# A hybrid Mamba-2, RG-LRU and GeGLU block: statement order on TensorE, ScalarE and VectorE

**Profile.** The page is one execution under the profiler, slowest core; times in us unless marked ns, Lnnn a source line. Parts: engine busy times, 40 slices in busy tenths (PEclk is TensorE's granted clock), DMA queues, the critical chain, the costliest instruction groups (busy, mean ns, idle before and its releaser), DMA issues.

```text
span 1832.0 us, 26408 instructions; the slowest of 8 cores (1822.1 to 1832.0 us)
## 1 busy us (share of the span) xinstructions
PE 1471.8 (80%) x8652; PEld 776.9 (42%) x8786; DVE 1223.0 (67%) x1762; ACT 1117.3 (61%) x1979; POOL 196.7 (11%) x257
## 2 busy tenths in 40 slices
PE   3557476645888969899889798997979899788997
PEld 2233233222444537744445444443444444345443
DVE  2478777868569546755795685569658655975762
ACT  3477777876579346544892674479457436963641
POOL 5002010100000002300000132000003300000330
PEclk9777777777899989999999899999989999998998
DMA  9999999892222522334226333342534333234332
GB/s 234 198 143 105 139 108 139 97 109 52 87 91 72 176 101 102 129 139 184 93 70 207 115 138 138 138 161 77 167 125 145 132 145 131 93 134 165 138 141 89
DMA packets 79946, 235.87 MB, mean 129 GB/s; under 512 B 5442, under 2 KB 51778, under 8 KB 60356
## 3 DMA queue, kind: packets, MB, share of 16 engines
q1 hardware_dynamic: 31828, 195.09, 30.0%
q0 software_dynamic: 47984, 39.10, 20.0%
HBM read 259.63 MB, written 47.19 MB: 167 GB/s over the span
## 4 chain that ended last, share of the span: by engine, by line
PE 52%; DVE 19%; issue 13%; ACT 11%; DMA 3%; DVEq 0%; POOL 0%; ACTq 0%; POOLq 0%
PE ps_pair L391 31%; PE ps_pair L790 8%; ACT s_gen L980 6%; DVE s_gen L1538 5%; PE ps_pair L482 3%; DVE s_gen L1680 3%; DMA s_slot<-w_in 3%; PE ps_pair L738 3%; DVE s_h_tok L1538 2%; DVE s_MT L1535 2%; DVE s_ybuf L1535 2%; ACT s_ya_tok L980 1%; ACT L980 1%; PE ps_pair L624 1%; DVE s_ya_tok L1538 1%
## 5 line engine op out<-in xcount | busy, mean ns | idle before, releaser
L1538 DVE SCALAR_TENSOR_TENSOR s_gen<-ps_pair,s_cvec,s_gen 128x510 f32<-128x510 f32 (+3 forms) x690 | 465.7, 742 | 97.7 <-ACT s_edge L980 91.9
L391 PE MATMUL ps_pair<-s_regB,s_slot 128*128 128x512 bf16 (+2 forms) x1930 | 419.1, 374 | 26.7 <-DVE s_gen L1538 13.5
L391 PE MATMUL ps_pair<-s_hT,s_slot 128*128 128x512 bf16 (+2 forms) x1519 | 343.7, 380 | 38.0 <-DMA s_slot<-w_in 14.3
L980 ACT ACTIVATE s_gen<-ps_pair,s_cvec 128x512 f32<-128x512 f32 x294 | 211.9, 771 | 175.6 <-PE ps_pair L391 133.1
L391 PEld LDWEIGHTS ps_pair<-s_regB,s_slot 128*128 128x128 bf16 x1968 | 194.3, 100 | 239.6 <-issue 45.9
L391 PEld LDWEIGHTS ps_pair<-s_hT,s_slot 128*128 128x128 bf16 x1552 | 153.1, 102 | 214.0 <-issue 69.8
L2168 POOL TENSOR_TENSOR s_regA<-s_gen 128x512 bf16<-128x512 f32 x96 | 124.6, 1298 | 758.0 <-ACT s_gen L980 755.6
L790 PE MATMUL ps_pair<-s_slot,s_regA 128*128 128x512 bf16 x753 | 169.1, 381 | 3.7 <-POOL s_regA L2168 2.9
L980 ACT ACT_TABLE_LOAD x106 | 136.0, 1283 | 40.6 <-DMA s_x_tok<-x 10.4
L980 ACT ACTIVATE s_ya_tok<-ps_pair 128x512 bf16<-128x512 f32 (+2 forms) x49 | 36.4, 742 | 185.7 <-PE ps_pair L624 89.8
L980 ACT ACTIVATE s_gen<-s_gen 128x512 f32<-128x512 f32 (+1 forms) x160 | 129.4, 809 | 18.9 <-DVE s_gen L1538 13.4
(11 more groups left out here) (206 smaller groups left out, 2038.6 us busy)
## 6 DMA issues: line engine op xcount, KB each, us to landing
s_slot<-wscr SPq DMA_DIRECT2D x145, 1024.0 KB, 6.0
s_x_tok<-x SPq DMA_DIRECT2D x36, 512.0 KB, 11.0
wscr<-w_up POOLq DMA_DIRECT2D x12, 1024.0 KB, 66.4
out<-s_x_tok SPq DMA_DIRECT2D x16, 512.0 KB, 2.8
wscr<-w_down POOLq DMA_DIRECT2D x6, 1024.0 KB, 54.6
s_slot<-w_in POOLq DMA_DIRECT2D x4, 1024.0 KB, 53.6
wscr<-w_in POOLq DMA_DIRECT2D x4, 1024.0 KB, 88.2
wscr<-s_slot SPq DMA_DIRECT2D x4, 1024.0 KB, 10.3
```

The source lines that it names most:

```text
L391: mm = pe.do.matmul(out, w[:, kc, co:co + 128], act_T[:, kc, cs], start=(kc == 0), stop=(kc == 7))
L980: return act.do.activation(out=out, in_=in_, func=func, **kw)
L1538: return dve.do.scalar_tensor_tensor(out=out, in0=a, scalar=s, in1=b, op0=op0, op1=op1)
```

**Starting point.**

- time, median of 3: 1831.29 us (1830.29 to 1832.70)
- the profiled execution's own time: 1833.58 us
- its span, slowest core: 1832.0 us
- spans of the eight cores: 1822.1 to 1832.0 us
- busy: TensorE: 1471.8 us (80%)
- busy: VectorE: 1223.0 us (67%)
- busy: ScalarE: 1117.3 us (61%), of it 106 table loads, 136.0 us
- chain that ended last: PE 52%, DVE 19%, issue 13%, ACT 11%, DMA 3%
- granted TensorE clock, mean of the span: 0.913

**Task.**

```python
h = rmsnorm(x, mix_pre_norm)
u = h @ w_in                                  # 1024 x 6672
u_z, u_xbc, u_dt, u_ly, u_lx, u_g = jnp.split(u, list(IN_SPLITS), axis=-1)
y_a = ssd_mixer(u_z, u_xbc, u_dt, ...)        # conv4, SiLU, chunked SSD scan, gated RMSNorm
y_b = rglru_mixer(u_ly, u_lx, ...)            # conv4, block-diagonal gates, linear scan, GeLU gate
g = jax.nn.sigmoid(u_g.reshape(b, s, 2, D_MODEL) + gate_b)
merged = g[:, :, 0, :] * (y_a @ w_proj_ssm) + g[:, :, 1, :] * (y_b @ w_proj_lru)
x = x + rmsnorm(merged @ w_out, mix_post_norm)
h = rmsnorm(x, ffn_pre_norm)
up = causal_dwconv(h @ w_ffn_up, ffn_conv_w, ffn_conv_b)      # 3 taps, 6144 channels
f_gate, f_val = jnp.split(up, 2, axis=-1)
f = (jax.nn.gelu(f_gate, approximate=True) * f_val) @ w_ffn_down
x = x + rmsnorm(f, ffn_post_norm)
```

**Change tried.** The calls in the lists of TensorE, ScalarE and VectorE are put in another order at many places, by one to three places each: in the start, the S tiles, the H tile, the own tiles, the norms ahead of the feed-forward part, and the down projection. No operation, tile, buffer or weight is added or taken away, and each event keeps its waits, which are computed anew from the order. The edit, with little context and without the parts of the start on ScalarE and of the down projection of the first own tile (two of its three engines); `@@ -646 @@` is a hunk that begins at line 646:

```diff
@@ -646 @@
...
     lx_kept(ti, 1)
-    to_tokens(ti, 1, 5)
     to_tokens(ti, 2, 6)
...
     to_tokens(ti, 3, 4)
+    to_tokens(ti, 1, 5)
     norm_T(1, nx, 0, 4)
...
     ri(ti, 3)
+    xb_kept(nx, 0)
     state_in(ti, 0)
-    xb_kept(nx, 0)
     lx_kept(ti, 2)
+    xb_kept(nx, 1)
     dt_in(nx, 2)
-    xb_kept(nx, 1)
     xb_kept(nx, 2)
...
@@ -677 @@
...
 def halo_tile(ti):
     nx = ti + 1
+    b_tokens(ti, 7)
+    to_tokens(ti, 1, 5)
     sums(ti, 2)
     lx_kept(ti, 1)
-    b_tokens(ti, 7)
-    to_tokens(ti, 1, 5)
     to_tokens(ti, 3, 4)
...
     norm_T(1, nx, 0, 4)
+    ri(ti, 3)
     norm_T(1, nx, 1, 5)
...
     norm_T(1, nx, 3, 7)
-    ri(ti, 3)
     ri(ti, 2)
...
     y_diag(ti, 3)
-    ri(ti, 5)
     ri(ti, 4)
     state_in(ti, 1)
+    ri(ti, 5)
     xb_kept(nx, 1)
...
@@ -864 @@
...
     z_chunk(ti, 0, 0, zk0, zw0, 2)
+    z_chunk(ti, 1, 0, zk0, zw0, 3)
     lk, lw = weights(ti, "lx", 0)
     lx_pair(ti, 0, lw, 0)
-    z_chunk(ti, 1, 0, zk0, zw0, 3)
     z_chunk(ti, 2, 0, zk0, zw0, 2)
...
         first_front(ti)
-    to_tokens(ti, 0, ssd_at())
     zk1, zw1 = weights(ti, "z", 1)
...
     z_chunk(ti, 0, 1, zk1, zw1, 2)
+    to_tokens(ti, 0, ssd_at())
+    to_tokens(ti, 1, ssd_at())
     z_chunk(ti, 1, 1, zk1, zw1, 3)
-    to_tokens(ti, 1, ssd_at())
     z_chunk(ti, 2, 1, zk1, zw1, 2)
...
@@ -893 @@
...
     for r in range(3):
-        state_in(ti, r)
         if r == 1:
...
         tally.same(("w_free", lk), ("lx", ti, 2 * r + 2))
+        state_in(ti, r)
         front(ti, r + 1)
...
@@ -909 @@
...
         y_T(ti, r)
+        ri(ti, 2 * r + 3)
         ri(ti, 2 * r + 2)
-        ri(ti, 2 * r + 3)
         y_diag(ti, r + 1)
...
@@ -957 @@
...
     norm_T(1, 0, j, 4 + j)
+dt_in(0, 2)
 xb_kept(0, 0)
-dt_in(0, 2)
-xb_kept(0, 1)
 decays(0, 3)
 xb_kept(0, 2)
+xb_kept(0, 1)
 xb_kept(0, 3)
...
@@ -1235 @@
...
     dt_out(nx)
-    lx_in(ti, 3)
     if MODES[nx] == "H":
         dt_log(nx)
+    lx_in(ti, 3)
     decays_out(nx)
+    xb_out(nx, 2)
     lx_cast(ti, 3)
+    xb_in(nx, 3)
     xb_out(nx, 1)
-    xb_out(nx, 2)
-    xb_in(nx, 3)
     lru_gates(ti, 3)
...
     lx_in(nx, 0)
-    xb_in(nx, 5)
     xb_out(nx, 3)
     lx_cast(nx, 0)
+    xb_in(nx, 5)
     xb_out(nx, 4)
...
@@ -1259 @@
...
     norm_in(1, nx, 2)
+    norm_in(1, nx, 1)
     norm_in(1, nx, 3)
     norm_in(1, nx, 0)
-    norm_in(1, nx, 1)
     xs_out(ti, 3)
...
@@ -1270 @@
...
     lru_gates(ti, 1)
-    seg_exps(ti, 3)
     lru_exps(ti, 1)
     lx_in(ti, 2)
+    seg_exps(ti, 3)
     state_out(ti, 0)
...
     xb_in(nx, 0)
+    lx_in(ti, 3)
     xb_in(nx, 1)
-    lx_in(ti, 3)
     xb_out(nx, 0)
...
@@ -1289 @@
...
     dt_log(nx)
+    flag_state()
     xb_out(nx, 2)
     xb_in(nx, 4)
+    xb_in(nx, 5)
+    xb_out(nx, 5)
+    decays_out(nx)
     xb_out(nx, 3)
-    xb_in(nx, 5)
-    flag_state()
-    decays_out(nx)
-    xb_out(nx, 5)
     xb_out(nx, 4)
...
 def own_tile(ti):
@@ -1308 @@
...
     lx_in(ti, 0)
-    xs_out(ti, 0)
     if ti == F0:
...
     z_out(ti, 0, 1)
+    xs_out(ti, 0)
     z_out(ti, 1, 1)
-    xs_out(ti, 1)
     z_out(ti, 2, 1)
...
         y_r(ti - 1, 3)
+    xs_out(ti, 1)
+    if ti == F0:
         y_T_out(ti - 1, 3)
     lru_gates(ti, 0)
+    xs_out(ti, 2)
     xs_out(ti, 3)
-    xs_out(ti, 2)
     ly_out(ti, 0)
...
@@ -1333 @@
...
         if r < 3:
-            state_out(ti, r)
             seg_exps(ti, r + 1)
             lx_cast(ti, r + 1)
+            state_out(ti, r)
             ly_out(ti, r + 1)
...
             lru_gates(ti, r + 1)
-    gates_out(ti, 5)
     if ti == F0:
         ly2_out()
+    gates_out(ti, 5)
     gates_out(ti, 4)
     y_T_out(ti, 3)
-    gates_out(ti, 6)
+    if ti + 1 < NT:
+        state_out(ti, 3)
     gates_out(ti, 7)
...
         mg2_out()
-    if ti + 1 < NT:
-        state_out(ti, 3)
+    gates_out(ti, 6)
     if ti == F0:
...
@@ -1376 @@
...
     norm_in(2, ti, 0)
+    wo_out(ti, 2)
     norm_r(2, ti, (0,))
-    wo_out(ti, 2)
-    norm_in(2, ti, 1)
     wo_out(ti, 3)
     wo_r(ti, 2)
+    norm_in(2, ti, 1)
     norm_r(2, ti, (1,))
+    wo_r(ti, 3)
     norm_out(2, ti, 0)
-    wo_r(ti, 3)
     norm_in(2, ti, 2)
...
@@ -1474 @@
...
         xb_out(nx, 0)
+        xb_out(nx, 1)
         xb_in(nx, 2)
+        down_square(ti, 0, 3)
+        down_square(ti, 0, 0)
+        down_square(ti, 0, 2)
         down_square(ti, 0, 1)
-        down_square(ti, 0, 0)
-        down_square(ti, 0, 3)
-        down_square(ti, 0, 2)
+        xb_in(nx, 4)
         xb_out(nx, 2)
-        xb_out(nx, 1)
-        xb_in(nx, 4)
         xb_in(nx, 3)
-        xb_out(nx, 4)
         xb_in(nx, 5)
         xb_out(nx, 3)
+        seg_exps(nx, 0)
         xb_out(nx, 5)
-        seg_exps(nx, 0)
         down_square(ti, 1, *DOWN_J)
+        xb_out(nx, 4)
     act.wait_ge(*on("dn_s", ti))
...
@@ -1847 @@
...
     lru_b(ti, 0)
+    xs_decay(ti, 3)
     lx_conv(ti, 1)
-    lru_scan(ti, 0)
     xs_decay(ti, 1)
     xs_decay(ti, 2)
-    xs_decay(ti, 3)
+    lru_scan(ti, 0)
     norm_h(1, nx, 0)
...
     lru_keep(ti, 0)
+    state(ti, 0)
     lru_ix(ti, 1)
-    state(ti, 0)
     xb_conv(nx, 0)
...
@@ -1868 @@
...
     dt_a(nx)
-    lru_ix(ti, 2)
-    lru_b(ti, 2)
     if MODES[nx] == "H":
...
         dt_L(nx)
+    lru_ix(ti, 2)
+    lru_b(ti, 2)
     lx_conv(ti, 3)
...
     xb_conv(nx, 3)
+    lru_ix(ti, 3)
+    lru_keep(ti, 2)
     xb_conv(nx, 4)
-    lru_keep(ti, 2)
-    lru_ix(ti, 3)
     lru_b(ti, 3)
...
     lru_scan(ti, 3)
-    lru_keep(ti, 3)
     xb_conv(nx, 5)
     decays(nx)
+    lru_keep(ti, 3)
 
 def halo_tile(ti):
     nx = ti + 1
+    b_out(ti)
     split(ti)
     flag_s()
-    b_out(ti)
     lru_ix(ti, 0)
+    h2_copy()
     lru_b(ti, 0)
-    h2_copy()
     lx_conv(ti, 1)
...
     norm_h(1, nx, 0)
+    xs_decay(ti, 0)
     xs_decay(ti, 1)
     norm_h(1, nx, 1)
-    lru_keep(ti, 0)
-    xs_decay(ti, 0)
     xs_decay(ti, 2)
     norm_h(1, nx, 2)
+    lru_keep(ti, 0)
     norm_h(1, nx, 3)
...
     state(ti, 0)
+    cb_out(ti, 3)
     lru_ix(ti, 1)
-    cb_out(ti, 3)
     lru_b(ti, 1)
...
     mix_weights(ti, 3)
+    y_scale(ti, 3)
     lru_scan(ti, 1)
-    y_scale(ti, 3)
     y_sum(ti, 3)
...
@@ -1922 @@
...
     lru_scan(ti, 2)
-    flag_l()
-    lru_keep(ti, 2)
     xb_conv(nx, 1)
-    lru_ix(ti, 3)
     xb_conv(nx, 2)
...
     dt_c(nx)
+    lru_ix(ti, 3)
     lru_b(ti, 3)
-    dt_L(nx)
     xb_conv(nx, 3)
     xb_conv(nx, 4)
+    flag_l()
+    dt_L(nx)
+    lru_keep(ti, 2)
     xb_conv(nx, 5)
     split(nx)
+    decays(nx)
     lru_scan(ti, 3)
...
     flag_h()
-    decays(nx)
 
 def own_tile(ti):
...
@@ -1966 @@
...
         lru_scan(ti, r)
-        lru_keep(ti, r)
+        y_norm(ti, r)
         if r < 3:
             xs_decay(ti, r + 1)
-        y_norm(ti, r)
         if ti == F0 and r < 3:
...
             mg2_bias(r + 1)
+        lru_keep(ti, r)
         if r < 3:
...
@@ -2017 @@
...
     norm_h(2, ti, 1)
-    norm_h(2, ti, 2)
     norm_out(ti, 1)
     wo_x(ti, 3)
+    norm_h(2, ti, 2)
     norm_h(2, ti, 3)
...
@@ -2070 @@
...
     else:
         dt_a(nx)
+        dt_c(nx)
         xb_conv(nx, 0)
-        dt_c(nx)
         dt_L(nx)
...
         decays(nx)
+        down_w(ti, 0, 0)
         split(nx)
-        down_w(ti, 0, 0)
         down_w(ti, 0, 3)
...
@@ -2136 @@
...
 xb_conv(0, 0)
-decays(0)
-xb_conv(0, 1)
 xb_conv(0, 2)
 xb_conv(0, 3)
+xb_conv(0, 4)
+xb_conv(0, 5)
+decays(0)
 dve.wait_ge(*on("bd_in"))
 dve.do.tensor_copy(out=bd[:, :, :], in_=bdf).then_inc(*up("v_const", "bd"))
-xb_conv(0, 4)
-xb_conv(0, 5)
 lx_conv(0, 0)
+xb_conv(0, 1)
 for ti, mode in enumerate(MODES):
...
```

More of the change, by code:

```diff
@@ L835, in ffn_down @@
             down_block(ti, 0, 1)
+            sums(nx, 6)
             kx, wx = weights(nx, "xb", 0)
             xb_pair(nx, 2, wx)
-            sums(nx, 6)
             down_block(ti, 0, 2)
@@ L1447, in ffn_down @@
                 norm_out(1, nx, 3)
+                norm_out(1, nx, 1)
                 norm_out(1, nx, 0)
-                norm_out(1, nx, 1)
                 dt_out(nx)
                 xb_in(nx, 0)
+                down_square(ti, 0, 0)
+                dt_log(nx)
+                decays_out(nx)
                 down_square(ti, 0, 2)
-                down_square(ti, 0, 0)
                 down_square(ti, 0, 1)
-                dt_log(nx)
                 down_square(ti, 0, 3)
-                decays_out(nx)
                 xb_in(nx, 1)
+                xb_in(nx, 2)
                 xb_out(nx, 0)
-                xb_in(nx, 2)
+                xb_in(nx, 4)
+                xb_in(nx, 3)
                 xb_out(nx, 1)
-                xb_in(nx, 3)
                 xb_out(nx, 2)
-                xb_in(nx, 4)
+                xb_out(nx, 4)
                 xb_in(nx, 5)
+                down_square(ti, 1, *DOWN_J)
                 xb_out(nx, 3)
                 xb_out(nx, 5)
-                down_square(ti, 1, *DOWN_J)
-                xb_out(nx, 4)
             else:
@@ L1514, in act_program @@
         decays_out(0)
-        xb_out(0, 2)
         xb_in(0, 3)
         xb_out(0, 1)
+        xb_out(0, 2)
```

(2 more changed lines are left out.)

**Estimate beforehand.** No one engine bounds the kernel where order matters: warm-up engines hand work on, VectorE fills the chunk loop, TensorE the feed-forward part. Terms -6 + 3 - 4 = -7 us, +1 for unpriced parts, gave 1825.0 us, range 1812.0 to 1842.0.

**After the run.** Run time went down by 1.3%.

The changed kernel takes 1807.72 us (1806.28 to 1808.67) against 1831.01 us in the same comparison: 23.3 us less, ratio 0.987 (95% interval 0.9857 to 0.9883).

A forecast was written before the change was run, and what follows sets the result against it.

The forecast's parts named there:

- The first conv product ahead of the state product: Warm-up tiles: state update fills VectorE's idle time, ScalarE's exps come about 2 us earlier; three tiles, 6 us off.
- The H tile: Last warm-up tile: could not be priced; left at 0 with some loss, +1 us together with the start of an own tile.
- The chunk loop: Own tiles: VectorE is kept full, so its earlier norm gives nothing; later state copy and product just fit; counted as 0.
- The norms ahead of the feed-forward part: VectorE evicts chunk 1 before computing h of chunk 2; TensorE starts about 1.3 us sooner in three tiles, 4 us off.
- The start: First tile's preparation: the bd cast now follows the last conv, and ScalarE's read waits for it; about 3 us more.
- The way to slower: Chunk loop: later state copy and product push twelve rounds by 1 us each, +12 us, some 1840 us; slower had 0.25.
- The extra table loads: End of two tiles: two extra loads fall where TensorE has other work; counted as 0.

**Why the prediction was right on the direction and wrong on the size.**

The main cause of the 23.3 us is that in the warm-up tiles a ring of dependent work sets the pace, and the change takes other work out of it or fills its waits. The ring is the recurrence's conv on VectorE, cast on ScalarE, gate product on TensorE, tanh and exps on ScalarE, the read of the next product, and the next conv. With the new order of the three S tiles (the warm-up tiles ahead of the last one, the H tile) alone the kernel took 1821.4 us, 9.7 us less (ratio 0.9947). In the traces of the whole change 13.5 us are gained by the first conv of tile 4 (485.0 us for 498.5); the four chunk loops give 5.1 us, and the stretches behind them 4.1 us. About 1 of the 4.8 us that the second S tile gains goes with a higher granted clock (0.77 for 0.75, TensorE busy 57.9 us for 59.0 with the S tiles' order alone), the rest with shorter waits.

- **The first conv product ahead of the state product: right.** The forecast was 2 us in each of three tiles. With this move alone the kernel took 7.1 us less (0.9961); the step from the second to the third conv fell by 0.7 to 2.4 us. The two waits that the forecast named, 2.76 and 1.99 us in the kernel before, are 0.81 and 0.24 us with it.
- **The rest of the S tiles: missed.** The forecast had nothing for the other moves. They are worth 2.6 us, the difference of 9.7 and 7.1 us, whose intervals overlap. In tile 1 the same step of 33.1 us became 30.7 us with the product alone and 29.4 us with all. One of the four decays moved from behind the conv to ahead of it, so that the norms can begin sooner, at 0.6 us in the step before; that this move is what shortens the step is argued, it was not run alone. A SiLU with its table load, moved into an idle time of ScalarE, gave 1.8 us by itself (0.999, with 1.0001 as the upper bound), less than I then expected.
- **The H tile: missed, and with the wrong sign.** The forecast left it unpriced, with +1 us. Its trace could have been read: four exps of the segment sums, with a wait of 1.27 us for TensorE, stood between gates and exps of the recurrence, 5.6 us from one to the other. With the H tile's new order alone that is 2.3 us, and the step falls from 33.0 to 28.6 us. In the whole change the tile takes 137.2 us for 142.1, but with the S tiles' new order alone it already took 140.0 us, so some 2.7 of the 4.9 us are left for its own order. The kernel's time with that order alone did not show it (1.0001, 0.9976 to 1.0027), so the share in the 23.3 us is read from traces. By the ratios, the H tile and the norms together are about 6 us: the changed kernel without the new own tiles and with most of the old start kept 15.7 of 23.8 us, and the S tiles are 9.7 of these. The intervals are as wide as that difference, so it is a rough size.
- **The chunk loop: the step that failed.** The forecast was that VectorE is full there, so that an earlier norm gives nothing; it was put at 0 and gave 5.1 us in the traces. VectorE is full, but part of its fullness was waiting for itself. The keep read what the scan directly ahead of it wrote, and the scaling overwrote what the norm directly ahead of it read. The round before and after (VectorE, timeline of tile 6: scan, keep, decay, norm, scaling, and then scan, norm, decay, keep, scaling):

```profile
1254.06 2.45 DVE L1680 TENSOR_TENSOR_SCAN s_gen<-s_gen,s_lru_h 128x512 f32<-128x512 f32 x2
1256.61 0.17 DVE L1690 COPY s_lru_h<-s_gen 128x2 f32<-128x2 f32 x1
1256.69 1.22 DVE L1535 TENSOR_TENSOR s_xs_dec<-s_regA,s_dec 128x1024 bf16<-128x1024 bf16 x1
1257.82 1.41 DVE L1538 SCALAR_TENSOR_TENSOR s_ya_tok<-s_ybuf,s_stat,s_rowb 128x512 bf16<-128x512 f32 x2
1259.40 1.29 DVE L1535 TENSOR_TENSOR s_ybuf<-ps_pair,s_exb 128x512 f32<-128x512 f32 x2 [0.17 <-DVE s_ya_tok L1538]
```

```profile
1232.61 2.45 DVE L1681 TENSOR_TENSOR_SCAN s_gen<-s_gen,s_lru_h 128x512 f32<-128x512 f32 x2
1234.97 1.39 DVE L1539 SCALAR_TENSOR_TENSOR s_ya_tok<-s_ybuf,s_stat,s_rowb 128x512 bf16<-128x512 f32 x2
1236.28 1.23 DVE L1536 TENSOR_TENSOR s_xs_dec<-s_regA,s_dec 128x1024 bf16<-128x1024 bf16 x1
1237.41 0.17 DVE L1691 COPY s_lru_h<-s_gen 128x2 f32<-128x2 f32 x1
1237.48 1.29 DVE L1536 TENSOR_TENSOR s_ybuf<-ps_pair,s_exb 128x512 f32<-128x512 f32 x2
```

  From the scan to the scaling it is 5.34 us before and 4.87 us after, for the same four pieces of work: 0.47 us in a round, and 5.1 us over the four loops. With the norm, decay and keep in this order and nothing else changed, the loops took 5.4 us less, so the cause of the shorter rounds is shown. But this move alone left the kernel's time as it was (1.001): behind the first loop TensorE's busy time grew by 2.6 us for the same 1887 matmuls, at a clock of 0.95 for 0.97, and the stretches behind the loops took 6.2 us more in all. With the own tiles' whole new order and most of the start's, the kernel was even 5 us slower (1.0028, 1.0012 to 1.0043), with four cores at a clock of 0.81 for 113 to 130 us. In the whole change own tiles and start together are worth about 8 us (0.9914 without them, 0.987 with them). That the loops' gain stays there, and not alone, is measured; why the clock and the idle time behind the loops fall out better there is not settled.
- **The norms ahead of the feed-forward part: right in mechanism, about right in size.** The forecast was 1.3 us in each of three tiles, 4 us. The changed kernel takes 1.7 us less to TensorE's first product in tile 5; with the norms' order alone the three stretches take 2.9 us less in the trace, and five of seven runs lie at 1825.3 to 1826.7 us against 1831 us (the other two at 1837.5 us). The ratio over all of them (0.9988, 0.9964 to 1.0011) leaves it unclear.
- **The start: the wait is real, its price is not settled.** The forecast was +3 us, from a cast that ran while VectorE had nothing else. That reading was wrong on the slowest core: there the cast stood between two SSD convs with no idle time on either side, so moving it also frees 1.2 us ahead. The cast behind the last conv makes the step to the recurrence's first conv 7.27 us on every core, for 4.2 to 5.2 us on seven cores and 6.9 us on one. The new start also puts one SSD conv (4.2 us of VectorE) behind that first conv, which the forecast left out. With own tiles and most of the start in the new order, and nothing else, the first conv of tile 4 came about 3 us later; in the whole change, against the kernel without these, it did not (485.0 and 485.2 us).
- **The way to slower: it did not come.** The forecast's risk was a push of 1 us in each of twelve rounds through the later state copy and state product. The rounds are 21.35 to 21.5 us for 21.8 us with both moves in. The 1840 us given for it do not follow from the forecast's own terms either: 1825 and 12 are 1837 us.
- **The extra table loads: right.** Two came on top between the second and third chunk loop, two between the third and fourth, and these stretches got 2.8 us shorter.

The sum was short in three places: the chunk loops (forecast 0, in the traces -5.1), the H tile (forecast +1, in the traces -4.9, of which 2.1 come with the S tiles' order alone), and the other moves of the S tiles (forecast 0, by the runs 2.6 us off). The forecast's +3 for the start is a fourth place, as far as the traces show. The range was too narrow for a change in which many of the moved calls had no price.

**What to carry to other kernels.**

Where no engine is full, find the ring of dependent work that sets the period, by the steps between equal marks (here the first operation of each conv), and list what each in-order engine does between two members of the ring: each such call is a price to be put in the sum, also in the stretch that looks too tangled to read. On a full in-order engine look for instructions that wait for the one directly ahead of them; an independent one in between fills the wait, here 0.47 us in a round. A gain in a stretch that one engine does not bound can be lost in the next that TensorE fills, so time the whole, and read TensorE's busy time at equal matmul counts before you call a move worthless.

**What the runs showed of the hardware.**

- VectorE instructions with no wait between them start 0.08 to 0.10 us before the recorded end of the one ahead (scan to norm above, 1235.06 and 1234.97 us); one that waits for the one ahead starts 0.10 to 0.17 us after it. Each such wait costs 0.2 to 0.27 us. The Trainium skill, VectorE: DVE Perf Modes, section The DRAIN you can't avoid, says that a semaphore after each operation cost nothing extra in its measurement of copies; here, with a wait on the operation directly ahead, the traces show these 0.2 us.
- Besides 1.00 (2.4 GHz) and 0.50 (1.2 GHz), the level that TensorE was granted in every trace once it had stood idle at the norms, two traces have a third level. With own tiles and most of the start in the new order, four cores were held at 0.81 for 113 to 130 us behind the first chunk loop, with TensorE busy 81.9 of 83 us of it; the stretch between the first two loops took 308.2 to 310.1 us in place of 296.7 to 301.2. The Trainium skill, TensorE: Matmul & The Clock Gate, part 1, The HAM clock gate, tells of a peak-current limiter that takes a whole die to 13/16 of the clock, which is 0.81. The level agrees; the extent in these two traces does not: cores 0 and 1 had 0.81 while cores 2 and 3 of the same die had 1.00 and 0.98, and with the old start in the changed kernel cores 2 and 3 had it for 93 and 99 us near the end while cores 0 and 1 did not.
- Own tiles in their old order took 296.7 to 303.0 us between the first two loops, from core to core and kernel to kernel. On one core, with the same 1887 matmuls and 34.1 us of idle time both times, TensorE was busy 264.4 us at a clock of 0.97 before and 267.0 us at 0.95 with the norm moved. A gain of 2 us in one such stretch can't be told from the clock by one profile.
